# Forget logits computed in four column groups behind the first half projection, with the transposed tokens evicted bank by bank

## The edit

- The transposes signal bank by bank; ScalarE evicts blocks 0, 1, 4, 5 and VectorE 2, 3, 6, 7, with one semaphore each, and the first half projection waits for each block alone.
- The forget logits leave their place ahead of the projections. Behind slot 0 eight matmuls on 32 weight columns write four column groups of the array (`tile_position`), each group summing two feature blocks, with the bias in group 0. VectorE copies the four partial results to SBUF, and behind slot 1 one matmul with a matrix of ones at equal column numbers adds them and spreads the sum over 128 partitions. VectorE builds that matrix from the identity at the start.
- The replicas of the weights' columns and of the bias fall away. What VectorE and ScalarE do with the logits, and in which order, stays.

```diff
--- before.py
+++ after.py
@@ -118,7 +118,9 @@
                 v = v.rearrange("p (a b c) -> p a b c", a=shape[0], b=shape[1])
             return v
 
-        wff = spare[:, 0:KC * P].rearrange("p (k n) -> p k n", n=P)
+        wff = spare[:, 0:KC * 32].rearrange("p (k n) -> p k n", n=32)
+        ff_sum = spare[:, 256:256 + P]
+        ff_ones = spare[:, 384:416]
         lvl_mask = spare[:, 1024:1536].bitcast(BF16).rearrange("p (l n) -> p l n", n=P)
         causal = spare[:, 1536:1792]
         restart = spare[:, 1792:2048].bitcast(BF16)
@@ -151,13 +153,14 @@
         fox_pt = scratch[:, 4608:5376].rearrange("p (a b) -> p a b", a=2)
         hg_t = scratch[:, 5376:5888]
         ff_t = scratch[:, 5888:6144]
+        ff_part = scratch[:, 4608:4864]
         win_a = scratch[:, 6144:6656].rearrange("p (a b) -> p a b", a=2)
         win_b = scratch[:, 6656:7168].rearrange("p (a b) -> p a b", a=2)
         win_inv = scratch[:, 7168:7680].rearrange("p (a b) -> p a b", a=2)
         hg_o = scratch[:, 7680:8192]
         b1_tmp = scratch[0:3 * E, 6144:8192]
         ones_row = scratch[0:1, 1024:1280]
-        ffb_row = scratch[0:1, 1280:1408]
+        ffb_row = scratch[0:1, 1280:1312]
         ffb_in_row = scratch[0:1, 1408:1416]
         wff_cols = scratch[:, 1536:1600].rearrange("p (k h) -> p k h", k=KC)
         xflat = xn[:, :, :].rearrange("p c n -> p (c n)")
@@ -242,8 +245,9 @@
         ident_ready, consts, wff_ready, b1_part, b1_rest = (sem("ident_ready"), sem("consts"), sem("wff_ready"),
                                                            sem("b1_part"), sem("b1_rest"))
         masks_ready = sem("masks_ready")
-        sumsq, rstd_ready, xn_ready, xT_done, hT_ready = (sem("sumsq"), sem("rstd_ready"), sem("xn_ready"),
-                                                          sem("xT_done"), sem("hT_ready"))
+        sumsq, rstd_ready, xn_ready, xT_done, hT_act, hT_dve = (
+            sem("sumsq"), sem("rstd_ready"), sem("xn_ready"), sem("xT_done"), sem("hT_act"), sem("hT_dve"))
+        ff_part_mm, ff_part_ready = sem("ff_part_mm"), sem("ff_part_ready")
         ff_done, ff_z, ff_ln, fox_lr = sem("ff_done"), sem("ff_z"), sem("ff_ln"), sem("fox_lr")
         proj_done, proj_out = sem("proj_done"), sem("proj_out")
         hg_ln, hg_karg, hg_kexp, hg_targ, hg_tln = (sem("hg_ln"), sem("hg_karg"),
@@ -581,13 +585,12 @@
                 act.wait_ge(x_in[c], 16)
                 act.activation(xn[:, c, :], h[:, c, :], ACT.Square, accum_out=ss[:, c:c + 1]).then_inc(sumsq, 1)
             act.dma_start(lbraw, hgrn_lb[0].rearrange("(c p) -> p c", p=P), allow_slow_non_contiguous=True).then_inc(lb_in, 16)
-            act.wait_ge(xT_done, TC)
             act.wait_ge(mixgain_in, 16)
-            for k in range(4):
-                ins = act.activation(hT[:, k, :], psum[:, 2 + k // 2, (k % 2) * T:(k % 2 + 1) * T], ACT.Copy,
-                                     scale=first_gain[:, k:k + 1])
-                if k % 2:
-                    ins.then_inc(hT_ready, 1)
+            for k in (0, 1, 4, 5):
+                if k % 2 == 0:
+                    act.wait_ge(xT_done, k // 2 + 1)
+                act.activation(hT[:, k, :], psum[:, 2 + k // 2, (k % 2) * T:(k % 2 + 1) * T], ACT.Copy,
+                               scale=first_gain[:, k:k + 1]).then_inc(hT_act, 1)
 
             act.wait_ge(b1_in, 48)
             act.activation(b1_parts[:, :], b1_tmp, ACT.Copy).then_inc(b1_part, 1)
@@ -800,28 +803,30 @@
             link(dve.memset(wff[:, :, :], 0.0))
             link(dve.memset(ffb_row, 0.0))
             dve.memset(ones_row, 1.0)
+            dve.wait_ge(ident_ready, 1)
+            link(dve.tensor_reduce(ff_ones, ident[:, :].rearrange("p (b j) -> p j b", j=32), AX, ALU.add))
+            dve.tensor_copy(ff_sum.rearrange("p (b j) -> p b j", j=32), ff_ones.unsqueeze(1).to_broadcast([P, 4, 32]))
 
             for c in range(TC):
                 dve.wait_ge(rstd_ready, c + 1)
                 dve.tensor_scalar(xn[:, c, :], h[:, c, :], rstd[:, c:c + 1], None, ALU.mult).then_inc(xn_ready, 1)
             dve.wait_ge(ff_in, 32)
-            for q in range(4):
-                dve.tensor_copy(wff[:, :, 32 * q:32 * q + FOX_H], wff_cols)
-                ins = dve.tensor_copy(ffb_row[:, 32 * q:32 * q + FOX_H], ffb_in_row)
-            ins.then_inc(wff_ready, 1)
-            dve.wait_ge(xT_done, TC)
+            dve.tensor_copy(wff[:, :, 0:FOX_H], wff_cols)
+            dve.tensor_copy(ffb_row[:, 0:FOX_H], ffb_in_row).then_inc(wff_ready, 1)
             dve.wait_ge(mixgain_in, 16)
-            for k in range(4, KC):
-                ins = dve.tensor_scalar(hT[:, k, :], psum[:, 2 + k // 2, (k % 2) * T:(k % 2 + 1) * T],
-                                        first_gain[:, k:k + 1], None, ALU.mult)
-                if k % 2:
-                    ins.then_inc(hT_ready, 1)
+            for k in (2, 3, 6, 7):
+                if k % 2 == 0:
+                    dve.wait_ge(xT_done, k // 2 + 1)
+                dve.tensor_scalar(hT[:, k, :], psum[:, 2 + k // 2, (k % 2) * T:(k % 2 + 1) * T],
+                                  first_gain[:, k:k + 1], None, ALU.mult).then_inc(hT_dve, 1)
 
             dve.wait_ge(b1_part, 1)
             dve.tensor_tensor(b1_tmp, b1_tmp, b1_parts[:, :], ALU.subtract).then_inc(b1_rest, 1)
 
+            dve.wait_ge(ff_part_mm, 1)
+            dve.tensor_copy(ff_part, psum[:, 6, 0:T]).then_inc(ff_part_ready, 1)
             dve.wait_ge(ff_done, 1)
-            dve.tensor_copy(fox_l, psum[:, 6, 0:T]).then_inc(ff_z, 1)
+            dve.tensor_copy(fox_l, psum[:, 6, T:2 * T]).then_inc(ff_z, 1)
             dve.wait_ge(ff_ln, 1)
             dve.wait_ge(consts, 1)
             link(dve.scalar_tensor_tensor(out=ff_t, in0=fox_l, scalar=0.0, in1=ff_t, op0=ALU.min, op1=ALU.subtract))
@@ -1225,13 +1230,25 @@
                 for k in range(KC):
                     last = pe.transpose(psum[:, 2 + k // 2, (k % 2) * T + c * P:(k % 2) * T + (c + 1) * P],
                                         xn[:, c, k * P:(k + 1) * P], ident[:, :])
-                last.then_inc(xT_done, 1)
-            pe.wait_ge(hT_ready, 4)
-            pe.wait_ge(wff_ready, 1)
-            pe.matmul(psum[:, 6, 0:T], ffb_row, ones_row, start=True, stop=False)
-            for k in range(KC):
-                last = pe.matmul(psum[:, 6, 0:T], wff[:, k, :], hT[:, k, :], start=False, stop=k == KC - 1)
-            last.then_inc(ff_done, 1)
+                    if c == 1 and k % 2:
+                        last.then_inc(xT_done, 1)
+
+
+
+            def forget_parts():
+
+                pe.wait_ge(wff_ready, 1)
+                pe.matmul(psum[0:32, 6, 0:T], ffb_row, ones_row, start=True, stop=False)
+                for j in range(2):
+                    for g in range(4):
+                        last = pe.matmul(psum[32 * g:32 * g + 32, 6, 0:T], wff[:, 2 * g + j, :], hT[:, 2 * g + j, :],
+                                         start=j == 0 and g > 0, stop=j == 1, tile_position=(0, 32 * g))
+                last.then_inc(ff_part_mm, 1)
+
+            def forget_total():
+
+                pe.wait_ge(ff_part_ready, 1)
+                pe.matmul(psum[:, 6, T:2 * T], ff_sum, ff_part, start=True, stop=True).then_inc(ff_done, 1)
 
             def project(n, half):
                 _, _, transposed = BLOCKS[n]
@@ -1241,6 +1258,8 @@
                     if n >= 2:
                         pe.wait_ge(proj_out, n - 1)
                 for k in range(KC):
+                    if n == 0 and half == 0:
+                        pe.wait_ge((hT_act, hT_dve)[k // 2 % 2], k // 4 * 2 + k % 2 + 1)
                     if transposed:
                         lhs, rhs = w[:, k, half * P:(half + 1) * P], hT[:, k, :]
                     else:
@@ -1255,7 +1274,8 @@
                 if n < 7:
                     pe.wait_ge(lvl_dec, n + 1)
                 if n == 0:
-                    pe.wait_ge(hT_ready, 4)
+                    pe.wait_ge(hT_act, 4)
+                    pe.wait_ge(hT_dve, 4)
                 if n >= 1:
                     pe.wait_ge(lvl_taken, n)
                 for c in range(TC):
@@ -1347,6 +1367,10 @@
 
             for s in range(NSLOT):
                 project(s // 2, s % 2)
+                if s == 0:
+                    forget_parts()
+                if s == 1:
+                    forget_total()
                 if s - 1 in SLOT_HEAD:
                     probT(SLOT_HEAD[s - 1])
                 if s - 2 in SLOT_HEAD:
```

## What the kernel has to compute

```python
D_MODEL, SEQ, DEPTH, FOX_HEADS = 1024, 256, 1, 8
IN_COLS = 3 * FOX_WIDTH + FOX_HEADS + 2 * HG_KWIDTH + 2 * HG_WIDTH + POOL_WIDTH   # 2824
N_EXPERTS, TOP_K, D_FF = 32, 4, 1024

def rmsnorm(x, g):
    xf = x.astype(jnp.float32)
    y = xf * lax.rsqrt(jnp.mean(xf * xf, axis=-1, keepdims=True) + RMS_EPS)
    return (y * g.astype(jnp.float32)).astype(x.dtype)

def fox_attention(q, k, v, logf):
    c = jnp.cumsum(logf, axis=-1)
...
        s = jnp.einsum('bhqd,bhkd->bhqk', qb, k).astype(jnp.float32) * scale
        s = s + cb[..., None] - c[:, :, None, :]
...

def mixer(h, w_in, b_f, fox_gain, lb, hg_gain, pool_w, pool_scale, w_out):
    proj = h @ w_in
    fq, fk, fv, ff, gq, gf, gi, gg, pu = split_projection(proj)
    logf = jax.nn.log_sigmoid((ff + b_f).astype(jnp.float32)).transpose(0, 2, 1)
    o_fox = fox_attention(heads(fq), heads(fk), heads(fv), logf)
...
    o_hg = hgrn2_chunked(gq..., gf..., gi..., lb...)
...
    o_pool = pool_mixer(pu, pool_w, pool_scale)
    return jnp.concatenate([o_fox, o_hg, o_pool], axis=-1) @ w_out

def reference(x, ...):
    h = x
    for l in range(DEPTH):
        h = h + mixer(rmsnorm(h, norm_mix[l]), w_in[l], ...)
        h = h + moe(rmsnorm(h, norm_moe[l]), w_router[l], b_router[l], w1[l], b1[l], w2[l], b2[l])
    return rmsnorm(h, norm_final)
```

## Where the time went without the edit

| | |
|---|---|
| time, median of 3 | 1094.31 us (1093.15 to 1094.33) |
| the profiled execution | 1092.69 us, span 1090.7 us |
| busy: TensorE matmul / VectorE / ScalarE / GpSimd | 92% / 28% / 14% / 4% |
| chain that ended last, by engine | DMA 51%, PE 43%, DVE 2%, ACT 2% |
| DMA by fortieths of the span (27.3 us each), GB/s | 283, 364, 130, 116, 193, 302, 298, 371, 414, then about 428 |
| mean granted clock of TensorE | 0.995 |

### Profiler output for the unedited kernel

The page is one execution under the profiler, slowest core; times in us unless marked ns, Lnnn a source line. Parts: engine busy times, 40 slices in busy tenths (PEclk is TensorE's granted clock), DMA queues, the critical chain, the costliest instruction groups (busy, mean ns, idle before and its releaser), DMA issues.

```text
span 1090.7 us, 12419 instructions
## 1 busy us (share of the span) xinstructions
PE 1008.7 (92%) x4859; PEld 419.7 (38%) x4859; DVE 310.2 (28%) x611; ACT 154.4 (14%) x280; POOL 45.2 (4%) x102
## 2 busy tenths in 40 slices
PE   6999999999999999999999999999999999999996
PEld 5888754333333333233333333333333333323332
DVE  3775423222222222111222222222222222111223
ACT  5522231111110011000111111111111011100112
POOL 6231100000000000000000000000000000000000
PEclk9999999999999999999999999999999999999999
DMA  9943578999999999999999999999999999999994
GB/s 283 364 130 116 193 302 298 371 414 427 428 430 427 430 428 428 428 428 430 427 430 428 428 428 428 430 427 430 428 428 428 428 430 427 430 427 427 428 424 176
DMA packets 49015, 422.49 MB, mean 387 GB/s; under 512 B 10082, under 2 KB 21346, under 8 KB 23042
## 3 DMA queue, kind: packets, MB, share of 16 engines
q1 hardware_dynamic: 45136, 421.57, 93.2%
q10 hardware_dynamic: 3858, 0.63, 0.4%
HBM read 421.14 MB, written 1.05 MB: 387 GB/s over the span
## 4 chain that ended last, share of the span: by engine, by line
DMA 51%; PE 43%; DVE 2%; ACT 2%; issue 1%; ACTq 0%; POOL 0%; SPq 0%; DVEq 0%; POOLq 0%
DMA w_ring<-in_w_dram 51%; PE psum L1491 20%; PE psum L1512 7%; PE psum L1248 5%; PE psum L1370 3%; PE psum L1534 1%; PE psum L1458 1%; PE psum L1270 1%; PE psum L1473 1%; PE psum L1292 1%; PE psum L1233 0%; PE psum L1466 0%; PE psum L1449 0%; PE psum L1485 0%; PE psum L1226 0%
## 5 line engine op out<-in xcount | busy, mean ns | idle before, releaser
L1491 PE MATMUL psum<-w_ring,arena 128*64 128x512 f32 x2024 | 455.3, 597 | 55.4 <-DMA w_ring<-in_w_dram 54.3
L1491 PEld LDWEIGHTS psum<-w_ring,arena 128*64 128x64 f32 x2024 | 140.9, 137 | 350.6 <-issue 232.1
L1512 PE MATMUL psum<-w_ring,arena 128*64 128x512 f32 x1024 | 226.8, 595 | 2.5 <-ACT arena L730 0.5
L1101 DVE TENSOR_SCALAR arena<-psum 128x512 f32<-128x512 f32 x32 | 22.1, 692 | 669.4 <-PE psum L1491 669.4
L1512 PEld LDWEIGHTS psum<-w_ring,arena 128*64 128x64 f32 x1024 | 71.8, 137 | 137.0 <-issue 131.7
L739 ACT ACTIVATE arena<-arena 128x512 f32<-128x512 f32 x32 | 20.2, 630 | 532.7 <-DVE arena L1101 532.7
L1118 DVE TENSOR_TENSOR h<-h,psum 128x1024 f32<-128x1024 f32 x62 | 72.3, 1206 | 3.3 <-PE psum L1534 3.3
L1534 PE MATMUL psum<-arena 64*128 64x512 f32 x248 | 61.6, 615 | 0.0
L1458 PE MATMUL psum<-xn,arena 128*64 128x512 f32 x248 | 58.5, 592 | 0.0
L1248 PE MATMUL psum<-arena,w_ring 128*128 128x256 f32 x224 | 50.3, 382 | 0.0
L743 ACT ACTIVATE arena<-psum 128x512 f32<-128x512 f32 x32 | 19.1, 597 | 216.8 <-PE psum L1512 216.8
(11 more groups left out here) (261 smaller groups left out, 565.4 us busy)
## 6 DMA issues: line engine op xcount, KB each, us to landing
w_ring<-in_w_dram SPq DMA_DIRECT2D x182, 2048.0 KB, 24.3
w_ring<-in_w_dram SPq DMA_DIRECT2D x17, 1024.0 KB, 6.4
w_ring<-in_w_in_dram SPq DMA_DIRECT2D x11, 1024.0 KB, 13.1
w_ring<-in_w_out_dram SPq DMA_DIRECT2D x4, 1024.0 KB, 11.2
arena<-in_w_dram SPq DMA_DIRECT2D x2, 1024.0 KB, 6.3
h<-in_x_dram SPq DMA_DIRECT2D x2, 512.0 KB, 4.6
spare<-in_w_dram SPq DMA_DIRECT2D x1, 1024.0 KB, 7.4
out_dram<-xn SPq DMA_DIRECT2D x2, 512.0 KB, 2.6
```

Of the source, the lines that this page charges most:

```text
L1101: dve.tensor_scalar(glu, pairs[:, :, 0], LIMIT, None, ALU.min).then_inc(glu_ready, 1)
L1491: last = pe.matmul(psum[g * SLOTS:(g + 1) * SLOTS, 3 + q, :], xe[:, k, :], w[:, g * F + q * 512:g * F + (q + 1) * 512], start=False, stop= ...
L1512: last = pe.matmul(psum[g * SLOTS:(g + 1) * SLOTS, 5, :], actT[:, k % 4, (k // 4) * SLOTS:(k // 4 + 1) * SLOTS], w2_ring[:, b, k, g * 512: ...
```

## Forecast, written ahead of the run

The first level was taken to wait for the forget logits through VectorE and ScalarE: logits 1.8 us later plus a third of a 1.7 us clock dip, about 2.4 us, reaching the end nearly whole. Forecast 1096.6 us, range 1094.4 to 1099.4.

## On the chip

The kernel needs nearly the same time, 0.22% more.

The changed kernel takes 1095.95 us (median of 15 executions, 1094.99 to 1098.40) against 1093.91 us of the kernel before in the same comparison (1092.19 to 1095.21): 2.04 us more by the medians, a ratio of 1.0022 with a 95% interval of 1.0015 to 1.0029. The profiled execution took 1096.63 us, with a span of 1094.3 us.

What follows compares the result with a forecast made beforehand.

Steps and rivals of the forecast that it cites:

- start its projections near 12.2 us instead of 19.77: TensorE's first projection, after the transposes: with evictions by banks it can start near 12.2 us, as block 0 is there.
- this is worth nothing: First level matmul: it waits for the forget logits through VectorE and ScalarE, so TensorE's earlier projections take no delay back.
- come to the first level 4 us sooner: TensorE ahead of the first level matmul: there 4 us sooner, though the level itself starts about 2.4 us later.
- The sum for the logits, 21.7 us: Forget logits ready: 12.2, plus 3.65, the parts, 3.65 again and 0.5 for the sum; 21.7 us, 1.8 later.
- the 1.2 estimated from two groups: Eight forget products in four column groups: about 1.2 us, as records take 0.43 us full width, 0.22 in two groups.
- A fall of the granted clock like that of 14 to 20 us before (0.72): First projection: the clock dip would fall on it and cost up to 1.7 us more; a third was taken.
- the delay reaches the end nearly whole: Up to about 218 us TensorE's order decides when slots come free, so a front shift reaches the end nearly whole.
- The rival that the prediction named: Front: no clock dip, four groups wholly at once; logits 21.3 us, delay 1.4, time 1095.7; "the same" had chance 0.37.

## Looking back

### Why the prediction was right, and which of its steps missed

The main cause: the forget logits became ready 2.10 us later (VectorE takes them at 22.07 instead of 19.97 us), and through a chain on VectorE and ScalarE that takes 24.88 us in both kernels the first HGRN level came 2.10 us later too (46.95 instead of 44.85 us). Nothing up to 213 us took that back. Seven kernels were profiled, the two and five variants. In six of them this distance lay between 24.86 and 24.89 us, with logits ready anywhere from 18.92 to 25.84 us. Only shortening ScalarE's bias copies, inside the chain, changed it, to 22.15 us.

In the profiled execution a second term came on top: the first level and the half projection behind it took 6.45 us instead of 4.81, at a granted clock that fell to 0.50. The 2.10 and this 1.64 us are all of its 3.74 us of delay at the mixer's output.

Step by step:

- The prediction said that TensorE would start its projections near 12.2 us instead of 19.77. It did, at 12.17.
- It said that this is worth nothing, as the first level waits for the chain and not for TensorE. Right. With the evictions bank by bank alone and the logits left ahead of the projections, TensorE was through with the projections ahead of the first level at 43.03 us, in the changed kernel at 43.12; the logits were 3.15 us sooner and the median 2.98 us lower. With the summing matmul right behind the column groups TensorE idled another 1.0 us for it, the logits came 2.23 us sooner, and the kernel took 1094.11 us, less than the changed kernel's 1095.95. With the sum one half projection later still, and the same work, it took 1101.29 us.
- It held that TensorE would come to the first level 4 us sooner. This missed. TensorE was there only 1.0 us sooner (43.1 instead of 44.1 us), since the projections at slots 4 and 6 waited 3.3 us for PSUM banks that ScalarE empties behind the logits. It costs nothing, but shows that the delay holds TensorE up in three places.
- The sum for the logits, 21.7 us, came out at 22.07. Its terms: the first half projection took 4.24 us, not 3.65, and that is the term mis-sized (in the profiles of two variants that are the same up to there, with TensorE's later waits filled and with shorter bias copies, it took 3.48 and 3.93); the eight products in four groups took 1.00 us, under the 1.2 estimated from two groups; bias and sum took 0.55 and 0.45 against 0.5 each; the second half projection took its 3.65. The Trainium skill (page "TensorEngine Tiling (Array Packing)", section "Theoretical Speedup") gives up to four times for a dimension of 32 or less. The trace agrees: 16 records in 1.00 us, where 16 of full width take 3.65.
- A fall of the granted clock like that of 14 to 20 us before (0.72) was charged to the first projection, with a third of 1.7 us. This step missed: the stretch now reads 1.00. The first half projection did take 0.6 us more, as much as was charged, but at a clock column of 1.00, so the size was met by luck. The fall of before had stretched the matmuls of the logits (5.35 us instead of 3.65), and so part of what the new order adds was given back there.
- Of a fall behind the first level the prediction had nothing. In the profiled execution it stands at 48 to 51 us, at 0.50, 1.2 GHz, after waits of 2.5 and 3.8 us, and is worth 1.64 us. In the seven profiles such a slow stretch stood there wherever TensorE had waited 3.83 us right ahead of it (four kernels), and not where it had waited 0.38 or 0.75 us (three). The Trainium skill (page "TensorE: Matmul & The Clock Gate", section "What's actually happening") describes the gate as set by how busy the engine has been. The trace agrees: with matmuls that no result needs put into those two waits, the two pieces behind the first level went from 1.37 + 5.08 back to 1.16 + 3.65 us.
- It held that the delay reaches the end nearly whole, although the transfers set the pace from some 218 us on. Right: the changed kernel was 3.73 us behind at 129 us, 3.75 at 170 us and 3.6 in the whole span of the profiled executions. The transfers stand at about 428 GB/s there in both, and those behind the first start only on slots that TensorE has freed, by the kernel's semaphores.

So the forecast of 1096.6 us stood 0.65 us from the measured 1095.95, and 0.40 of that is its base: it went out from 1094.31 us, the median of three executions, where the kernel before took 1093.91 in the comparison. The rise was forecast as 2.3 us and measured as 2.04. The rival that the prediction named, no fall of the clock in the front and the four groups at once, with 1095.7 us, came nearer than the forecast itself. That the rise is so close is in part luck. The profiled execution lost 1.64 us more in a place that the prediction does not have, and the logits came at 20.91, 21.76 and 22.07 us in three kernels that do the same up to there, so that their moment alone is uncertain by about a microsecond.

What stays open is why the medians do not follow the first level in two variants. With the waits filled the first level came 1.16 us sooner and without that slow stretch, and the median stayed at 1095.89 us; its profile has another fall of the clock between the mixer's output and the first experts, worth 1.65 us. With shorter bias copies the first level came at 43.91 us, sooner than in the kernel before, and yet the median of 1095.32 us is 2.5 us above that of the kernel before in the same comparison (1092.81). Seven of its twelve executions had a mean granted clock of 0.991 or 0.992 and took 1095.11 us or more, and the five at 0.995 or 0.996 at most 1094.20. But the mean clock does not order the times in general: in a comparison of 29 executions the kernel before took longer in the twelve at 0.997 (1093.60 to 1095.15 us) than in the ten at 0.995 (1092.46 to 1093.83). The difference in span of the two profiled executions, 3.6 us, is also more than that of the medians, 2.04. How much of the median is the clock was not settled.

The two halves of the change worked against each other. The evictions bank by bank alone, with the logits left ahead of the projections, took 1092.97 us, a ratio of 0.9990 (0.9981 to 1.0000) to the kernel before. Moving the logits behind the first half projections cost about 3 us on top of that.

### What to carry to other kernels

When an engine gets through its own work sooner, ask what the next meeting point waits for: here TensorE gained 7.6 us at the start of its projections and met a chain on VectorE and ScalarE whose start had moved back by 2.1 us. A small product that feeds a long serial chain belongs as early as its inputs allow, even if the big engine idles for it: here 1.0 us of idle time bought 1.8 us. Find the distance between the product and its last consumer in the chain of waits; if it is the same in every variant, the moment of the product sets when that consumer starts. The time of the whole kernel can hold more: here each fall of TensorE's clock took 1.5 to 1.7 us, as much as the effect sought, so compare the starts in the profiles as well as the medians.

### What the runs showed of the hardware

- Four column groups of 32 columns overlap almost wholly: 16 records of 128x256 in 1.00 us against 3.65 in full width, with bias and summing matmul 2.0 us in all. In full width at the same clock it would be about 4.1 us, an estimate from 3.65 us and two records for the bias of 0.23 us each.
- In the profiles a fall of the granted clock to 0.50 stood over the first level or the half projection behind it in the four kernels in which TensorE had idled for 3.83 us right ahead of them, and cost 1.47 to 1.65 us. In the three in which it had idled for 0.75 us or less there was none.
- At the start TensorE ran at about half its later pace although the granted clock reads 1.00: 16 transpose records took 3.65 us at 8.5 us, and three of the same form 0.33 us later on, 0.228 against 0.11 us each. The first half projection took 4.24 us in the changed kernel's profile and 3.48 in that with TensorE's later waits filled, with the same instructions; the evicted blocks were all there at 13.1 us in both, so it was not they that held it up. With the evictions bank by bank alone TensorE made 3, 4 and 4 full-width records in the three microseconds from 14 us, where it later makes 6 or 7, again at 1.00. The Trainium skill (page "TensorE: Matmul & The Clock Gate", section "What's actually happening") says that the default state is the throttled one and activity releases it; the paces agree with that, the clock column does not show it.
- With the waits filled the fall behind the first level (48 to 51 us, 1.64 us) is gone, and another stands at 160 to 168 us, worth 1.65. The kernel with the summing matmul later has both, 1.65 and 1.64 us, so the second does not need the absence of the first.
